# The value projection of a gated block as seven block products of Strassen's scheme, with GpSimd summing weights

## The diff under test

Tokens, inner dimension and a stretch of 1024 output columns are each halved, and the four products of the halves are replaced with seven products of sums of blocks; two such units (u = 0, 1) cover the 2048 columns. Each product runs over four tiles k and two blocks of 128 tokens, so that one weight tile feeds 12 matmuls. Three of the products in each unit use a plain block of activations, four use a sum of blocks: GpSimd (and in one case VectorE) sums the normed activations (`hf`, `gv_s`), and ScalarE and VectorE split the sums into two parts. Four of the seven use summed weights: GpSimd sums a loaded tile with an extra tile (`gv_aux`) or with another stage buffer, in place, before ScalarE rounds it. Results are put together out of PSUM by ScalarE (the first product) and VectorE (28 additions); the division by the root mean square moves into the layer norm's factors, the layer norm's statistics and the sums of the spatial weights move into `g_u`.

```diff
+GV_BANKS = [0, 1, 2, 3, 0, 1, 2, 3, 0, 1, 2, 0, 3, 2]
...
-    wsT_h, wsT_l = (put(f"wsT_{n}", [P, GROUPS, P], kb, F32R) for n, kb in (("h", 32), ("l", 40)))
+    wsT_h, wsT_l = (put(f"wsT_{n}", [P, GROUPS, P], kb, F32R, of=SG) for n, kb in (("h", 0), ("l", 8)))
+    gv_aux = [put("gv_aux0", [P, 2, T], 80), put("gv_aux1", [P, 2, T], 16, of=SG)]
+    hf = put("hf", [P, KD, T], 0, of=SG)
+    gv_s = [put(f"gv_s{n}", [P, 4, 256], kb) for n, kb in enumerate((48, 16, 20, 40))]
+    gv_sl = [put(f"gv_sl{n}", [P, 4, 256], kb, F32R) for n, kb in enumerate((48, 56, 32, 40))]
+    gv_sh = [put(f"gv_sh{n}", [P, 4, 256], kb, F32R) for n, kb in enumerate((52, 60, 36, 44))]
...
+            if L.name == "g_v":
+                L.lpg = 7
+                if g % 2 == 0:
+                    for k0, c in ((0, c0), (4, c0), (4, c0 + T), (0, c0), (0, c0), (4, c0), (4, c0 + T)):
+                        for kp in range(2):
+                            loads.append((L, k0 + 2 * kp, 2, c, w))
...
+    def gv_tile(r):
+        q = r - GV.load0
+        return (q // 14, (q % 14) // 2, q % 2) if 0 <= q < 28 else (0, 0, 0)
+    def gv_sum(r):
+        u, j, kp = gv_tile(r)
+        return 8 * u + 2 * (j - 2) + kp + 1 if 2 <= j <= 5 else 0
+    def gv_bank(idx, b):
+        p = 2 * GV_BANKS[idx] + b
+        return ps[4 * ((GV.group0 + p // 4) % 2) + p % 4]
+    def gv_out(n, g):
+        return v_g[:, 4 * g:4 * g + 4, n, :]
...
+            if L.name == "g_v":
+                u, j, kp = gv_tile(r)
+                if j == 2:
+                    if u:
+                        sp_.wait_ge(S("gv_sum"), gv_sum(r - 4))
+                    rows = slice((k0 - 4) * P, (k0 - 2) * P)
+                    sp_.dma_start(gv_aux[kp][:, :, :], L.w[rows, c0:c0 + w].rearrange("(k p) n -> p k n", p=P)).then_inc(S(f"moved{kp}"), 16)
+                if j == 4:
+                    sp_.wait_ge(S("gv_sum"), gv_sum(r - 2))
+                if j == 5:
+                    sp_.wait_ge(S("gv_sum"), gv_sum(r - 2))
+                    sp_.dma_start(gv_aux[kp][:, :, :], src).then_inc(loaded[r % 4], 16)
+                    return
...
+        def gv_product(idx):
+            u, j = divmod(idx, 7)
+            freed = [(group_read[GV.group0 - 2 + idx // 2]) if idx < 4 else None][0]
+            if idx >= 4:
+                before = max(m for m in range(idx) if GV_BANKS[m] == GV_BANKS[idx])
+                v, p = divmod(before, 7)
+                freed = ("gv_p1", 2 * v + 2) if p == 0 else ("gv_out", 14 * v + {1: 2, 2: 6, 3: 4, 4: 10, 5: 12, 6: 14}[p])
+            pe.wait_ge(S(freed[0]), freed[1])
+            if idx == 7:
+                pe.wait_ge(S("rstd_ok"), 3)
+            if 2 <= j != 5 and u == 0:
+                pe.wait_ge(S("side_lo"), {2: 1, 3: 2, 4: 3, 6: 4}[j])
+            for k in range(4):
+                r = GV.load0 + 2 * idx + k // 2
+                if k % 2 == 0:
+                    pe.wait_ge(S("lo_ready"), r + 1)
+                if j < 2 and u == 0:
+                    pe.wait_ge(S("act_lo"), GV.items[4 * j + k] + 1)
+                if idx == 3 and k == 2:
+                    pe.wait_ge(S("gv_out"), 2)
+                    token_sums(2, gv_bank(1, 1), 0)
+                if idx == 5 and k == 3:
+                    pe.wait_ge(S("diag_ok"), 3)
+                    pe.wait_ge(S("gv_out"), 4)
+                    pe.matmul(gv_bank(3, 1)[:, :], ones[:, :], sq[0][:, :], start=True, stop=True).then_inc(S("rstd_done"), 1)
+                for b in range(2):
+                    if j in (0, 1, 5):
+                        at = slice(256 * (j == 5) + b * P, 256 * (j == 5) + (b + 1) * P)
+                        ah, al = (t[:, k + 4 * (j > 0), at] for t in (a0h, a0l))
+                    else:
+                        n = {2: 0, 3: 2, 4: 1, 6: 3}[j]
+                        ah, al = (t[n][:, k, b * P:(b + 1) * P] for t in (gv_sh, gv_sl))
+                    mm = three(gv_bank(idx, b)[:, :], ah, al, w_hi[r % 2][:, k % 2, :], w_lo[r % 2][:, k % 2, :], k == 0, k == 3)
+                if k % 2 == 1:
+                    mm.then_inc(S("ring_used"), 1)
+        for idx in range(14):
+            gv_product(idx)
+        linear("g_u", second={6: ws_sums})
...
+            if gv_sum(r):
+                act.wait_ge(S("gv_sum"), gv_sum(r))
...
-        def v_read(L, g, n, bank):
-            if g == 0 and n == 0:
-                act.wait_ge(S("nrm_ok"), 3)
-            act.activation(v_g[:, 4 * g:4 * g + 4, n, :], bank[:, :].rearrange("p (g d) -> p g d", g=4), ACT.Identity,
-                           scale=nrm[:, n:n + 1]).then_inc(S(L.read), 1)
+        def gv_first(u):
+            act.wait_ge(S("ring_used"), GV.load0 + 14 * u + 2)
+            for b in range(2):
+                act.activation(gv_out(2 + b, 2 * u), gv_bank(7 * u, b)[:, :].rearrange("p (g d) -> p g d", g=4), ACT.Copy)\
+                    .then_inc(S("gv_p1"), 1)
+        def gained(k):
+            act.wait_ge(S("x_new"), 16 + k + 1)
+            act.activation(hf[:, k, :], xT[:, k, :], ACT.Identity, scale=gain("h_g", k)).then_inc(S("act_hf"), 1)
+        def gv_sum_hi(n):
+            act.wait_ge(S("gv_s"), n + 1)
+            act.activation(gv_sh[n][:, :, :], gv_s[n][:, :, :], ACT.Copy).then_inc(S("side_hi"), 1)
...
+        for idx in range(14):
+            if idx == 0:
+                gv_sum_hi(0)
+            split_to(GV.load0 + 2 * idx + 1)
+            if idx == 1:
+                for k in range(4, KD):
+                    gained(k)
+            if idx == 3:
+                gv_sum_hi(1)
+            if idx == 6:
+                gv_sum_hi(3)
+            if 9 <= idx < 13:
+                ws_hi(idx - 9)
+            split_to(GV.load0 + 2 * idx + 2)
+            if idx % 7 == 1:
+                gv_first(idx // 7)
+            if idx == 2:
+                gv_sum_hi(2)
+        linear("g_u", extra=[nothing] * 6 + [v_normed(m) for m in range(MB)], near=True)
...
+        def gv_add(n, g, bank, of):
+            dve.tensor_tensor(gv_out(n, g), bank[:, :].rearrange("p (g d) -> p g d", g=4), gv_out(*of), ALU.add).then_inc(S("gv_out"), 1)
+        def gv_stats(n):
+            def do():
+                dve.wait_ge(S("gv_out"), 28)
+                for g in range(4):
+                    dve.bn_stats(bn_st[:, n, g, :], gv_out(n, g)).then_inc(S("bn_done"), 1)
+            return do
+        def gv_results(idx):
+            u, j = divmod(idx, 7)
+            if j in (0, 2):
+                return
+            f0, f1, done = 2 * u, 2 * u + 1, 14 * u
+            dve.wait_ge(S("ring_used"), GV.load0 + 2 * idx + 2)
+            for b in range(2):
+                bank = gv_bank(idx, b)
+                if j == 1:
+                    dve.wait_ge(S("gv_p1"), 2 * u + b + 1)
+                    gv_add(b, f0, bank, (2 + b, f0))
+                if j == 3:
+                    gv_add(b, f1, bank, (2 + b, f0))
+                if j == 4:
+                    dve.wait_ge(S("gv_out"), done + 5 + b)
+                    gv_add(2 + b, f1, bank, (2 + b, f0))
+                if j == 5:
+                    gv_add(2 + b, f0, bank, (2 + b, f0))
+                if j == 6:
+                    dve.wait_ge(S("gv_out"), done + 9 + b)
+                    gv_add(b, f1, bank, (b, f1))
+            if j == 3:
+                for b in range(2):
+                    dve.wait_ge(S("gv_out"), done + 3 + b)
+                    gv_add(2 + b, f0, gv_bank(idx - 1, b), (b, f1))
+            if j == 4:
+                for b in range(2):
+                    gv_add(b, f1, gv_bank(idx, b), (b, f1))
+        def gv_sum_lo(n):
+            dve.wait_ge(S("side_hi"), (1, 3, 2, 4)[n])
+            dve.tensor_tensor(gv_sl[n][:, :, :], gv_s[n][:, :, :], gv_sh[n][:, :, :], ALU.subtract).then_inc(S("side_lo"), 1)
...
-        linear("g_v", v_stats, [nothing, nothing, norm(2, 1e-5, "g_v")] + [ws_low(q) for q in range(4)] + [ws_bias])
+        for idx in range(14):
+            if idx == 0:
+                gv_sum_lo(0)
+            split_to(GV.load0 + 2 * idx + 1)
+            if idx == 5:
+                dve.wait_ge(S("nrm_ok"), 3)
+                for m in range(MB):
+                    t = dve.tensor_scalar(sq[0][:, m * P:(m + 1) * P], ident, nrm[:, m:m + 1], None, ALU.mult)
+                t.then_inc(S("diag_ok"), 1)
+            if idx == 2:
+                dve.wait_ge(S("gv_s"), 2)
+                dve.tensor_tensor(gv_s[2][:, :, :], gv_s[1][:, :, :], hf[:, 0:4, 0:256], ALU.subtract).then_inc(S("gv_s"), 1)
+            if idx == 3:
+                gv_sum_lo(1)
+            if idx == 6:
+                dve.wait_ge(S("rstd_done"), 3)
+                dve.tensor_copy(rstd[:, :], gv_bank(3, 1)[:, :]).then_inc(S("rstd_ok"), 1)
+            if idx:
+                gv_results(idx - 1)
+            if 9 <= idx < 13:
+                ws_low(idx - 9)
+            if idx == 6:
+                gv_sum_lo(3)
+            split_to(GV.load0 + 2 * idx + 2)
+            if idx == 2:
+                gv_sum_lo(2)
```

(123 more changed lines are left out.)

## The program it belongs to

```python
# T = 512 tokens, D = 1024, A_WIDTH = 2048; everything is float32
def rms_norm(x, g):
    return x * rsqrt(mean(x * x, -1) + 1e-5) * g

def gmlp_mixer(h, w_in, ln_g, ln_b, ws, bs, w_out):    # the gated block; h = rms_norm(x, a_norm_g)
    z = h @ w_in                                        # w_in: 1024 x 6144
    u, v, g = split(z, 3, axis=-1)                      # each 512 x 2048
    v = layer_norm(v, ln_g, ln_b)
    v = v.reshape(b, nc, CHUNK, A_GROUPS, A_GROUP_DIM)
    sv = einsum('gts,bcsgd->bctgd', tril(ws), v) + bs.T[:, :, None]
    y = u * sv.reshape(b, s, A_WIDTH) * silu(g)
    return y @ w_out
...
x = first_block(...)      # latent attention layer, then a stick-breaking layer, each with a gated extra input
return second_block(x, ...)   # gmlp_mixer, then a sliding-window attention layer, then a last rms_norm
```

## The kernel as it stood

| what | before |
|---|---|
| time, median of 3 runs | 1293.05 us (1292.37 to 1293.23) |
| the profiled execution: own time, span | 1292.65 us, 1290.9 us |
| TensorE (PE) busy | 1271.5 us, 99% |
| VectorE (DVE) busy | 737.8 us, 57% |
| ScalarE (ACT) busy | 620.3 us, 48% |
| GpSimd (POOL) busy | 276.7 us, 21% |
| chain of work that ended last | PE 94%, DVE 3%, ACT 1%, DMA 1% |
| granted TensorE clock | 0.999 of full speed |
| HBM read, mean rate | 101.55 MB, 80 GB/s |

### Profiler output for the unedited kernel

One profiled execution on the slowest core, in us unless ns is written; L12 is line 12 of the kernel. 1 busy time (PEld: TensorE's weight loads), 2 busy tenths in 40 slices (PEclk: granted clock), 3 DMA queues, 4 the chain that ended last, 5 costly groups with the idle time before them and its releaser, 6 DMA issues.

```text
span 1290.9 us, 17319 instructions
## 1 busy us (share of the span) xinstructions
PE 1271.5 (99%) x6462; PEld 1053.3 (82%) x6462; DVE 737.8 (57%) x1201; ACT 620.3 (48%) x1116; POOL 276.7 (21%) x309
## 2 busy tenths in 40 slices
PE   7999999999999999999999999999999999999998
PEld 6998788788888887777888888888888888888876
DVE  5656898834752235787444653325476435578843
ACT  5379788733532233787244433414243234256732
POOL 2228878500000000012100000000000000579720
PEclk9999999999999999999999999999999999999999
DMA  5232100032223333221333323332333322321111
GB/s 191 83 118 66 45 14 26 33 114 98 82 99 98 98 98 107 74 50 50 115 98 98 95 85 98 98 99 66 86 92 103 123 98 66 115 82 34 50 66 66
DMA packets 73430, 108.91 MB, mean 84 GB/s; under 512 B 3988, under 2 KB 31880, under 8 KB 73224
## 3 DMA queue, kind: packets, MB, share of 16 engines
q1 hardware_dynamic: 72144, 103.64, 25.9%
q0 software_dynamic: 1088, 4.17, 1.1%
q10 hardware_dynamic: 120, 0.05, 0.0%
HBM read 101.55 MB, written 2.10 MB: 80 GB/s over the span
## 4 chain that ended last, share of the span: by engine, by line
PE 94%; DVE 3%; ACT 1%; issue 1%; DMA 1%; SPq 0%; POOL 0%; DVEq 0%; ACTq 0%; POOLq 0%
PE ps L532 25%; PE ps L534 24%; PE ps L533 24%; PE ps L736 3%; PE ps L896 2%; PE ps L876 2%; PE ps L897 2%; PE ps L749 1%; PE ps L909 1%; PE ps L986 1%; PE ps L715 1%; PE ps L1045 1%; PE ps L763 1%; PE ps L764 1%; DMA x_tok<-in_x 1%
## 5 line engine op out<-in xcount | busy, mean ns | idle before, releaser
L1695 DVE TENSOR_TENSOR w_lo<-stage,w_hi 128x1024 fp32r<-128x1024 f32 (+4 forms) x188 | 223.2, 1188 | 416.4 <-ACT w_hi L1151 416.2
L1151 ACT ACTIVATE w_hi<-stage 128x1024 fp32r<-128x1024 f32 (+4 forms) x188 | 191.0, 1016 | 464.7 <-PE ps L534 461.5
L532 PE MATMUL ps<-a0h,w_hi 128*128 128x512 f32 x512 | 203.9, 398 | 0.8 <-DVE q_lo L2291 0.8
L534 PE MATMUL ps<-a0h,w_lo 128*128 128x512 f32 x512 | 199.8, 390 | 0.0
L533 PE MATMUL ps<-a0l,w_hi 128*128 128x512 f32 x512 | 199.5, 390 | 0.0
L532 PE MATMUL ps<-w_hi,a0h 128*128 128x512 f32 (+1 forms) x320 | 121.9, 381 | 0.1
L534 PE MATMUL ps<-w_hi,a0l 128*128 128x512 f32 (+1 forms) x320 | 119.9, 375 | 0.0
L533 PE MATMUL ps<-w_lo,a0h 128*128 128x512 f32 (+1 forms) x320 | 119.8, 374 | 0.0
L2392 POOL TENSOR_TENSOR small<-small 128x16 f32<-128x16 f32 (+2 forms) x14 | 32.3, 2310 | 388.2 <-DVE small L1773 284.7
L532 PEld LDWEIGHTS ps<-a0h,w_hi 128*128 128x128 f32 x512 | 96.2, 188 | 21.1 <-issue 2.1
L534 PEld LDWEIGHTS ps<-a0h,w_lo 128*128 128x128 f32 x512 | 96.1, 188 | 20.4
(11 more groups left out here) (328 smaller groups left out, 2701.8 us busy)
## 6 DMA issues: line engine op xcount, KB each, us to landing
stage<-in_a_w_in SPq DMA_DIRECT2D x48, 512.0 KB, 3.7
stage<-in_ple_w_gate SPq DMA_DIRECT2D x16, 512.0 KB, 3.5
stage<-in_w_kv_shared SPq DMA_DIRECT2D x16, 512.0 KB, 3.6
stage<-in_sb_w_in SPq DMA_DIRECT2D x16, 512.0 KB, 3.7
stage<-in_a_w_out SPq DMA_DIRECT2D x16, 512.0 KB, 3.5
stage<-in_b_w_in SPq DMA_DIRECT2D x16, 512.0 KB, 3.8
stage<-in_mla_w_in SPq DMA_DIRECT2D x8, 512.0 KB, 3.9
stage<-in_sb_w_out SPq DMA_DIRECT2D x8, 512.0 KB, 3.7
```

Source lines behind the costliest of these rows:

```text
L532: pe.matmul(bank, wh, mh, start=start and not seeded, stop=False, skip_group_check=seeded)
L534: return pe.matmul(bank, wl, mh, start=False, stop=stop, skip_group_check=seeded)
L1151: act.activation(slab(w_hi[r % 2], L, nk, w), slab(stage[r % 4], L, nk, w), ACT.Copy).then_inc(S("hi_ready"), 1)
L1695: dve.tensor_tensor(slab(w_lo[r % 2], L, nk, w), slab(stage[r % 4], L, nk, w), slab(w_hi[r % 2], L, nk, w), ALU.subtract)\
```

## A guess before measuring

The prediction took TensorE to bound the kernel where the change acts. Its terms, -10.9 + 10 + 3 + 8 + 3 = +13 us, gave 1306 us, between 1297 and 1317 us, with a chance of 0.88 for slower.

## On the chip

The edit cost 2.7% of the run time.

| what | before | after |
|---|---|---|
| time, median | 1292.82 us (1292.37 to 1293.23, 4 runs) | 1327.84 us (1327.03 to 1329.72, 4 runs) |
| ratio, 95% interval | | 1.0273 (1.0261 to 1.0286) |
| the profiled execution: own time, span | 1292.65 us, 1290.9 us | 1327.03 us, 1325.1 us |
| chain of work that ended last | PE 94%, DVE 3%, ACT 1% | PE 87%, DVE 7%, ACT 3% |

What follows compares the result with a forecast made beforehand.

Steps and rivals of the forecast that it cites:

- 48 matmuls fewer, at 0.226 us each, give 10.9 us: Value projection: 384 matmuls become 336, so 48 x 0.226 = 10.9 us leave the path that sets the end.
- GpSimd's 16 sums cost about 3 us, as a chain of load, sum and next load: Weight sums, at least 2 x 1.28 us each; four stage buffers chain load, sum and next load: about 3 us, both halves.
- The first products wait about 10 us for the old layer's tail and for VectorE: Start of the value projection: products 0 and 1 need all eight inner tiles by 723.9; product 1 ends near 734, 10 us lost.
- The fourth product waits about 3 us for a token sum: Product 3 waits for a token sum passing through GpSimd, VectorE, ScalarE and VectorE again: about 3 us more.
- Blocks of VectorE in seven products cost about 8 us: Four PSUM additions take 2.7 us, VectorE has about 1.5 us free per tile; seven such products wait about 8 us together.

## Looking back

### Why the prediction was wrong

The forecast was the right direction, slower, but 13 us where 35.0 us were measured, beyond the upper end of its range (1317 us). The main cause of the outcome was missing from its sum: GpSimd's sums hold up VectorE. Its sums and VectorE's instructions with two SBUF inputs did not run side by side. With GpSimd's sums of weights and of activations replaced by powers of a few columns, under the same waits and of about the length of unhindered sums, the kernel took 1307.59 us instead of 1327.84: 20.2 of the 35.0 us. With the weight sums alone replaced it took 1312.69 us, 15.2 us less.

The Trainium skill has a rule for such pairs, in "SBUF — State Buffer", section "Who interferes with whom": VectorE with two inputs in SBUF contends with a GpSimd instruction that reads SBUF, and whichever comes second blocks fully. For sums the traces agree: a remainder that began at 797.67 us, inside a sum that ended at 798.65, ended 1.08 us after that sum, against its usual 1.22 us alone, and additions with one input in PSUM kept their 0.64 us beside a sum. For GpSimd's powers they do not: a remainder that began inside a power of 2.43 us, which reads SBUF too, took its usual 1.23 us.

Step by step:

- **48 matmuls fewer, at 0.226 us each, give 10.9 us.** The count is right (6414 matmuls against 6462), and so is the price at full clock. Nothing of it shows in the time, since the waits are larger.
- **GpSimd's 16 sums cost about 3 us, as a chain of load, sum and next load.** This is the step that failed: replacing these 16 sums alone gave back 15.2 us, not 3. The price of one sum, at least 2.56 us, was about right (2.4 us unhindered, up to 3.4 us in the changed kernel). But its cost was looked for in GpSimd's own lateness, and the real one is on the other engine: the weight remainders on VectorE took 1633 ns instead of 1224 on average, and the remainders of the token sums 2292 ns instead of 1218. With stand-ins of about the same length, ScalarE still waited for GpSimd four times in the second half of the columns, 7.3 us in all, but TensorE has only two gaps over 1.1 us there (1.6 and 1.4 us), and ahead of both VectorE's list, with four additions and the remainder of a spatial weight, was what ended last.
- **The first products wait about 10 us for the old layer's tail and for VectorE.** Without GpSimd's sums the gaps of the first two products are 3.1, 4.5 and 0.7 us, some 8 us. The mechanism was right. In the changed kernel it is worse: the sums held up VectorE there too (one step of the old layer's tail took 2.87 us instead of 0.68), and the remainder of the seventh of the eight inner tiles came at 733.9 us, against 725.8 before the change and 725.5 without GpSimd's sums.
- **The fourth product waits about 3 us for a token sum.** Without GpSimd's sums 2.0 us; in the changed kernel 7.3 us, as a token sum of 3.42 us, a weight remainder of 2.19 us and a token remainder of 3.36 us followed one another on VectorE, where each takes 1.2 us alone.
- **Blocks of VectorE in seven products cost about 8 us.** Right in amount, wrong in kind, and the count does not follow from the change: four products are followed by four additions, six by two. Without GpSimd's sums the four additions of a product mostly fit in (two gaps over 1.1 us in the whole second unit). But one gap of 5.8 us comes from order alone: the token remainder that the seventh product needs first stood behind a weight tile that could not start until the sixth had ended. Moving that part ahead of the tile, with everything else of the changed kernel kept, gave 1321.38 us, 6.5 us less.
- **Not in the sum: TensorE's clock.** Behind gaps of several us, matmuls started 0.43 us apart instead of 0.23 for some 3 us; the granted clock of one such stretch was 0.50. About 33 matmuls of the changed kernel show that distance, 33 x 0.2 = 6.6 us; without GpSimd's sums about 31, 6 us. This is an estimate from the trace; no run takes it away alone.

That the kernel with stand-ins for GpSimd's sums (1307.59 us) lies close to the forecast of 1306 does not make the rest of the sum right: the lateness of the sums hardly reached TensorE, the clock was left out, and the two errors have opposite signs.

That the hold-up costs only where VectorE has no slack was shown in the kernel before the change, with 16 such sums added on GpSimd: from 745 to 805 us each weight remainder took about 2.5 us, and TensorE lost nothing, because 24 matmuls (5.4 us) stand over each tile. All of the 8.1 us that it became slower arose ahead of that, while VectorE was still full of the old layer's work. So the sums on GpSimd were dear where VectorE had no slack: ahead of that point for lack of a free moment, and with the halved time per tile for lack of cover.

### What to carry to other kernels

Before giving GpSimd element-wise work as if it were a free engine, look at what VectorE does at that time: if its instructions there have two inputs in SBUF and feed the bottleneck, a sum as large as these (128x1024) is paid on VectorE's list, unless there is slack between them. A scheme that saves an eighth of the matmuls by using each weight tile half as often also halves the time in which the tile must be prepared; compare that time with the preparation chain (here 2.7 us against 1.06 + 1.22 us) and with everything else on the same in-order engine. And put what the next product needs first ahead of any work that waits for the current one to end.

### What the runs showed of the hardware that was not expected

- Not every GpSimd instruction with inputs in SBUF holds VectorE up for its whole length. Powers of 128x13, 2.43 us each without a hold-up, ran beside two-input remainders that took their usual 1.22 us; a remainder that began inside a sum of 128x1024 of about the same length (2.4 us) ended only 1.08 us after it.
- Two inputs in SBUF are not the whole condition. In the kernel before with sums added, four `tensor_scalar` instructions of VectorE, with one 128x128 input in SBUF and a column of factors, took 2.98 us beside a sum and 0.88 without one.
- The hold-up works both ways: sums that began while a remainder ran took about 3.0 to 3.4 us instead of 2.4.
- TensorE's matmuls ran at half speed behind a gap: after 3.6 us without a matmul start they were 0.43 us apart at 713 us and 0.23 us at 716 us. Where the distance was 0.43 us throughout (739.2 to 742.4 us), the granted clock was 0.50.
